# Four memory-projection chunks moved from the end of the expert stage to between its steps, and the window attention's fill, gate and split points reordered

**Profiler page.** How to read it: one execution, slowest core, us unless ns; L and a number is a source line. 1 busy time by engine, 2 the same in 40 slices (tenths; PEclk the granted TensorE clock), 3 DMA queues, 4 the chain that set the end, 5 groups by cost and what they waited for, 6 DMA issues and landing times.

```text
span 2537.7 us, 30048 instructions
## 1 busy us (share of the span) xinstructions
PE 2473.7 (97%) x12010; PEld 2019.3 (80%) x12010; DVE 1249.2 (49%) x1747; ACT 1110.3 (44%) x1706; POOL 886.2 (35%) x390
## 2 busy tenths in 40 slices
PE   8989999999999999999999999999999999999998
PEld 7778868888777888878788888777888878788886
DVE  2995468886586357372610111676466362510112
ACT  3344247775458374243422222466473253322222
POOL 4462110000232444432344344323444332444444
PEclk9999999999999999999999999999999999999999
DMA  6332359999321333332233233222333332233232
GB/s 221 92 88 72 109 188 394 394 383 333 99 67 51 98 93 100 116 108 75 77 98 125 92 93 99 76 59 67 100 95 97 108 108 75 92 94 122 83 100 83
DMA packets 220218, 318.76 MB, mean 126 GB/s; under 512 B 17200, under 2 KB 176048, under 8 KB 219952
## 3 DMA queue, kind: packets, MB, share of 16 engines
q1 hardware_dynamic: 202384, 286.34, 34.6%
q10 hardware_dynamic: 15536, 22.62, 2.6%
q0 software_dynamic: 2160, 7.89, 0.8%
HBM read 301.06 MB, written 15.75 MB: 125 GB/s over the span
## 4 chain that ended last, share of the span: by engine, by line
PE 84%; DVE 12%; ACT 2%; issue 1%; DMA 1%; POOL 0%; ACTq 0%; DVEq 0%; SPq 0%
PE ps L721 79%; PE ps L902 3%; PE ps L736 2%; DVE ix L2434 1%; DVE top L2432 1%; DVE stats L2301 1%; DVE ps L2220 1%; DVE rows L2378 1%; DVE x_lo L2214 1%; DVE pair_l L2611 1%; DVE rows L2381 0%; ACT sc L1977 0%; ACT pair_h L1853 0%; DVE sc L2776 0%; DVE nmax L2753 0%
## 5 line engine op out<-in xcount | busy, mean ns | idle before, releaser
L661 POOL TENSOR_TENSOR w_lo<-w_raw,w_hi 128x1024 fp32r<-128x1024 f32 x331 | 812.7, 2464 | 1316.4 <-ACT w_hi L1610 1316.3
L721 PE MATMUL ps<-x_hi,w_hi 128*128 128x512 f32 x1624 | 639.4, 394 | 14.1 <-DVE x_lo L2214 9.7
L721 PE MATMUL ps<-x_lo,w_hi 128*128 128x512 f32 x1624 | 633.0, 390 | 0.0
L721 PE MATMUL ps<-x_hi,w_lo 128*128 128x512 f32 x1624 | 632.7, 390 | 0.0
L1610 ACT ACTIVATE w_hi<-w_raw 128x1024 fp32r<-128x1024 f32 x331 | 342.4, 1053 | 457.5 <-PE ps L721 435.3
L721 PEld LDWEIGHTS ps<-x_hi,w_hi 128*128 128x128 f32 x1624 | 305.3, 188 | 85.0 <-issue 12.4
L721 PEld LDWEIGHTS ps<-x_lo,w_hi 128*128 128x128 f32 x1624 | 305.1, 188 | 64.4
L721 PEld LDWEIGHTS ps<-x_hi,w_lo 128*128 128x128 f32 x1624 | 305.5, 188 | 62.3 <-issue 0.5
L2911 DVE TENSOR_TENSOR fhd<-fsg,ps 128x512 f32<-128x512 f32 x44 | 30.1, 687 | 382.7 <-PE ps L721 382.7
L2611 DVE TENSOR_TENSOR pair_l<-pair_raw,pair_h 128x2048 fp32r<-128x2048 f32 x84 | 189.8, 2287 | 31.1 <-ACT pair_h L1853 31.1
L1853 ACT ACTIVATE pair_h<-pair_raw 128x2048 fp32r<-128x2048 f32 x84 | 157.9, 1911 | 2.8 <-ACT yb L1868 2.8
(11 more groups left out here) (434 smaller groups left out, 4197.2 us busy)
## 6 DMA issues: line engine op xcount, KB each, us to landing
w_raw<-in_w_in SPq DMA_DIRECT2D x102, 512.0 KB, 3.7
w_raw<-in_ffn_wi SPq DMA_DIRECT2D x88, 512.0 KB, 3.5
pair_raw<-in_w_gate SPq DMA_DIRECT2D x56, 512.0 KB, 6.2
pair_raw<-in_w_up SPq DMA_DIRECT2D x56, 512.0 KB, 7.9
pair_raw<-in_w_down SPq DMA_DIRECT2D x56, 512.0 KB, 7.1
w_raw<-in_ffn_wo SPq DMA_DIRECT2D x44, 512.0 KB, 3.5
w_raw<-in_w_out SPq DMA_DIRECT2D x24, 512.0 KB, 3.5
kv_raw<-in_ckv_w SPq DMA_DIRECT2D x20, 512.0 KB, 4.0
```

The costliest lines, as they stand in the source:

```text
L661: pool.tensor_tensor(w_lo[:, slot, :], w_raw[:, slot, :], w_hi[:, slot, :].bitcast(F32), ALU.subtract).then_inc(lo_done, 1)
L721: ins = pe.matmul(o, a, b, start=first, stop=last)
```

**Timings so far.**

- median of 3 runs: 2541.15 us (2539.49 to 2541.45)
- profiled execution: its time: 2539.49 us
- profiled execution: its span: 2537.7 us
- TensorE matmul busy: 2473.7 us (97%)
- VectorE, ScalarE, GpSimd busy: 1249.2, 1110.3, 886.2 us
- mean DMA rate: 126 GB/s
- mean granted TensorE clock: 0.997

**Task.**

```python
# first block: projection, sparse attention + SSD mixer, norm, then the experts
x = layer_norm(ALPHA * x + mixed, ln1_g[l], ln1_b[l])
ffn = hier_moe(x, w_route_group[l], b_route_group[l], w_route_expert[l],
               b_route_expert[l], w_gate[l], w_up[l], w_down[l])
x = layer_norm(ALPHA * x + ffn, ln2_g[l], ln2_b[l])
...
# second block, two layers (512 tokens, width 1024, memory of 256 rows)
def cross_attention(u, mem, cq_w, ckv_w, co_w):
    q = (u @ cq_w).reshape(B, S, CROSS_HEADS, CROSS_HEAD_DIM)
    k, v = jnp.split(mem @ ckv_w, 2, axis=-1)        # depends on mem and weights alone
    ...
def swa_sink_branch(q, k, v, sinks, cos, sin):
    q = apply_partial_rope(q.reshape(B, S, N_Q_HEADS, HEAD_DIM), cos, sin)
    ...
    scores = jnp.einsum('bnqhgd,bnjhd->bnhgqj', qb, kb).astype(jnp.float32) * (HEAD_DIM ** -0.5)
    ...
    probs = jax.nn.softmax(jnp.concatenate([scores, sink], axis=-1), axis=-1)[..., :-1]
    out = jnp.einsum('bnhgqj,bnjhd->bnqhgd', probs.astype(vb.dtype), vb)
```

**Change tried.** Chunks 22 to 25 run after steps 8, 10, 12 and 14 of the expert stage, each from the same buffer, whose loads are issued at units 6, 8, 10 and 12; six chunks are left for after the last step. Units 11 and 12 are stored beside steps 11 and 15, and unit 12 uses bank 7. The first gates' product moves from bank 4 to bank 7. Waits on the chunks' copies move, a wait of GpSimd on the last chunk is gone, and ScalarE waits for the norm's parameters ahead of unit 13. In the window attention three fill steps move from before the first transposes to later batches, the points at which ScalarE copies gates and splits weights change, and VectorE turns queries 3 and 4 before the first scores.

```diff
@@ -313,27 +313,27 @@
     tap_p = place("tap_p", [P, T], F32, 28)
     kv_front = [place(f"kv_front{i}", [P, SLAB], F32, 56 + 4 * i) for i in range(2)]
     kv_beside = place("kv_beside", [P, SLAB], F32, below + 32)
-    kv_tail = [place(f"kv_tail{i}", [P, SLAB], F32, 4 * i if i < 6 else below + 4 * i) for i in range(8)]
+    kv_tail = [place(f"kv_tail{i}", [P, SLAB], F32, 4 * i) for i in range(6)]
     kv_stage = [place(f"kv_stage{i}", [P, T], F32, early + 2 * i) for i in range(4)]
     kv_stage_yb = place("kv_stage_yb", [P, T], F32, 80)
     kv_stage_sel = place("kv_stage_sel", [P, T], F32, 84)
-    kv_stage_tail = [place(f"kv_stage_tail{i}", [P, T], F32, 48 + 2 * i) for i in range(4)]
+    kv_stage_tail = [place(f"kv_stage_tail{i}", [P, T], F32, 48 + 2 * i) for i in range(3)]
     kvs = nc.dram_tensor("kvs", (LAYERS, KV_UNITS // LAYERS, P, T), F32, kind="Internal").ap()
 
     def kv_slab(f):
 
         if f < 20:
             return kv_raw[f % 3]
-        return kv_front[f - 20] if f < 22 else kv_beside if f < 24 else kv_tail[f - 24]
+        return kv_front[f - 20] if f < 22 else kv_beside if f < 26 else kv_tail[f - 26]
 
     def kv_staged(u):
 
         if u < 10:
             return kv_stage[u % 4]
-        return kv_stage_yb if u == 10 else kv_stage_sel if u == 11 else kv_stage_tail[u - 12]
+        return kv_stage_yb if u == 10 else kv_stage_sel if u < 13 else kv_stage_tail[u - 13]
 
     Z_BANK = (2, 3, 6, 7)
-    KV_BANK = [7, 7, 7, 7, 7, 3, 7, 7, 7, 0, 7, 7, 0, 5, 6, 7]
+    KV_BANK = [7, 7, 7, 7, 7, 3, 7, 7, 7, 0, 7, 7, 7, 5, 6, 7]
     xb_h = place("xb_h", [P, 2, D], F32R, early + 16)
     xb_l = place("xb_l", [P, 2, D], F32R, early + 24)
     xs = nc.dram_tensor("xs", (BLOCKS * P, ROW), F32, kind="Internal").ap()
@@ -401,10 +401,10 @@
 
 
     BATCHES2 = len(UNITS2) // 2
-    FILL_FIRST = (4, 7, 3)
+    FILL_FIRST = (4, 5, 2)
 
     def fill_steps(b):
-        return 3 if b % 3 else 4
+        return 3 if b % 2 else 4
 
     assert sum(FILL_FIRST) + sum(fill_steps(b) for b in range(BATCHES2 - 1)) == KD * KD
 
@@ -412,8 +412,8 @@
 
         return 3 * (b // 2) + (2 if b % 2 == 0 else 3)
 
-    GATE_AT = (1, 3, 5, 8, 10, 12, 15, 17)
-    SPLIT_AT = (1, 2, 4, 6, 8, 11, 12, 16, 17)
+    GATE_AT = (1, 4, 6, 8, 11, 13, 15, 17)
+    SPLIT_AT = (3, 4, 7, 9, 12, 14, 16, 17)
 
     def width1(unit):
         return (unit[0] + 1) * P
@@ -611,7 +611,6 @@
             load_up(0, 1)
             load_kv(20)
             load_kv(21)
-            load_kv(22)
             load_up(1, 0)
             load_up(1, 1)
             for u in range(UNITS):
@@ -625,17 +624,19 @@
                 if u == 4:
                     for b in range(SPILL):
                         spilled.append(sync.value_load(spill_no[0:1, b:b + 1], min_val=0, max_val=GROUPS - 1))
-                if u == 8:
-                    kv_used(22)
-                    load_kv(23)
+                if u in (6, 8, 10, 12):
+                    f = 22 + (u - 6) // 2
+                    if f > 22:
+                        kv_used(f - 1)
+                    load_kv(f)
                 if u % PER_GROUP == 1 and 2 <= u // PER_GROUP + 1 < BLOCKS:
                     load_block(u // PER_GROUP + 1)
             pairs = 3 * UNITS
-            for f in range(24, 32):
-
-                i = (f - 24) // 2
+            for f in range(26, 32):
+
+                i = (f - 26) // 2
                 if f % 2 == 0:
-                    sync.wait_ge(pair_used if i == 2 else pair_lo, pairs - 6 + i + 1 if i < 3 else pairs)
+                    sync.wait_ge(pair_lo if i < 2 else pair_used, pairs - 6 + i + 1)
                 load_kv(f)
             sync.wait_ge(pair_lo, pairs)
             for l in range(LAYERS):
@@ -698,7 +699,6 @@
             for t in range(NT):
                 pool.indirect_dma_start(ysum[:, t, :], None, ys, bass.IndirectOffsetOnAxis(slot_no[:, t:t + 1], 0))\
                     .then_inc(gathered, 16)
-            pool.wait_ge(kv_full, 16)
             for n in range(N_FIRST, SLABS):
                 low(n % RING, n + 1)
 
@@ -930,8 +930,6 @@
                 early = range(2 * (NT - 1))
                 if banks_in_use:
                     pe.wait_ge(s["summed"], done.at("summed", NT - 1))
-                else:
-                    pe.wait_ge(kv_out, 14)
                 for t in range(NT - 1):
                     pe.wait_ge(s["normalised"], done.at("normalised", t + 1))
                     turn_tile(t, early)
@@ -939,8 +937,6 @@
                     pe.wait_ge(s["summed"], done.at("summed", NT))
                 pe.wait_ge(s["last_normalised"], done.at("last_normalised", 1))
                 turn_tile(NT - 1, early, "transposed")
-                if not banks_in_use:
-                    pe.wait_ge(kv_out, 16)
                 for t in range(NT):
                     turn_tile(t, range(early.stop, KD), "transposed" if t == NT - 1 else None)
                 done.passed(**NORM)
@@ -1198,13 +1194,12 @@
                            "first_rows" if t == NT - 1 else None)
                 pe.wait_ge(s["first_block"], done.at("first_block", 2))
                 turn_rows(0)
-                pe.wait_ge(kv_out, 11)
-                kv(22)
 
             def choose_first_gates():
                 pe.wait_ge(s["slots_ready"], done.at("slots_ready", 1))
+                pe.wait_ge(kv_out, 11)
                 for t in range(NT):
-                    mm(ps[:, 4, 0:PER_GROUP], sel[:, t, :], rows[:, t, D:ROW], t == 0, t == NT - 1,
+                    mm(ps[:, 7, 0:PER_GROUP], sel[:, t, :], rows[:, t, D:ROW], t == 0, t == NT - 1,
                        "first_gates" if t == NT - 1 else None)
 
             def turn_block(b):
@@ -1272,14 +1267,8 @@
                     gate_and_up(step, 0)
                 if step == 0:
                     choose_first_gates()
-                if step == 1:
-                    pe.wait_ge(s["first_gates_copied"], done.at("first_gates_copied", 1))
                 if step:
                     turn_hidden(step - 1)
-                if step == UNITS:
-                    beside = kv_steps(23)
-                    for _ in range(5):
-                        next(beside)
                 if step < UNITS:
                     gate_and_up(step, 1)
                     if step % PER_GROUP == 2 and step // PER_GROUP + 1 < BLOCKS:
@@ -1287,15 +1276,23 @@
                 if step:
                     down(step - 1)
                     free_pair()
+                if step in (8, 10, 12, 14):
+                    free_now()
+                    if step == 8:
+                        pe.wait_ge(s["first_gates_copied"], done.at("first_gates_copied", 1))
+                    if step == 12:
+                        pe.wait_ge(kv_out, 12)
+                    kv(22 + (step - 8) // 2)
             free_now()
-            for _ in beside:
-                pass
-            for f in range(24, 30):
-                kv(f)
-            pe.wait_ge(kv_out, 12)
+            kv(26)
+            kv(27)
+            stage_end(4)
+            kv(28)
+            kv(29)
+            pe.wait_ge(kv_out, 13)
             kv(30)
             kv(31)
-            stage_end(4)
+            pe.wait_ge(kv_out, 16)
 
 
             for l in range(LAYERS):
@@ -1669,6 +1666,8 @@
                 act.wait_ge(kv_full, u + 1)
                 if u >= 4:
                     act.wait_ge(kv_stored[u % 4], 16 * (u // 4))
+                if u == 12:
+                    act.wait_ge(kv_stored[11 % 4], 16 * (11 // 4 + 1))
                 act.activation(kv_staged(u)[:, :], ps[:, KV_BANK[u], :], ACT.Copy).then_inc(kv_out, 1)
                 act.wait_ge(kv_out, u + 1)
                 act.dma_start(kvs[u // 8, u % 8], kv_staged(u)[:, :]).then_inc(kv_stored[u % 4], 16)
@@ -1887,7 +1886,7 @@
             block_high(0)
             pair_high(3)
             act.wait_ge(s["first_gates"], done.at("first_gates", 1))
-            act.activation(xblk[:, 0, D:ROW], ps[:, 4, 0:PER_GROUP], ACT.Copy).then_inc(s["first_gates_copied"], 1)
+            act.activation(xblk[:, 0, D:ROW], ps[:, 7, 0:PER_GROUP], ACT.Copy).then_inc(s["first_gates_copied"], 1)
             for step in range(1, UNITS + 1):
                 u = step - 1
                 act.wait_ge(s["both_full"], done.at("both_full", u + 1))
@@ -1906,15 +1905,16 @@
                 if step + 1 < UNITS:
                     pair_high(pair_of(step + 1, 0))
                     pair_high(pair_of(step + 1, 1))
+                if step in (11, 15):
+                    kv_store(step // 4 + 9)
             block_store(BLOCKS - 1)
             assert slab.n == L_BASE, slab.n
-            kv_store(11)
             load_norm("ln2_g", "ln2_b", 0)
+            act.wait_ge(s["params_landed"], done.at("params_landed", 16 * 10))
             stage_end(4)
-            kv_store(12)
             kv_store(13)
-            normalise_tiles(beside=lambda: kv_store(14), in_banks=False)
-            kv_store(15)
+            kv_store(14)
```

(7 more changed lines are left out.)

**After the run.** Change in run time: +1.0%.

The changed kernel takes 2566.92 us (median of 4 runs, 2563.2 to 2568.36) against 2540.5 us: a ratio of 1.0101, 95% interval 1.0089 to 1.0114. It is 26.4 us slower, more than three times the 8 us that were forecast and outside the range. The profiled executions have spans of 2537.7 and 2562.7 us, 25.0 us apart.

A forecast was written before the change was run, and what follows sets the result against it. TensorE was taken to bound the kernel before and after; 12.6 (expert stage) - 3.5 (store, gather) - 1.0 (chunk copy) + 1 (clock) - 1 (attention) = +8 us, so 2549 us, range 2543 to 2554 us.

The forecast's parts named there:

- the attention: Window attention: reordering wins back waits of 1.22 and 0.39 us, less VectorE's bank reading; -0.5 a layer, -1 us in all.
- the direction: Whole kernel: the change makes it slower, chance 0.78; within 0.2% had 0.15, faster 0.07.
- main mechanism of the memory part: Expert stage: four chunks moved among steps where TensorE hardly idles add 4 x 3.6 = +14.4 us to the path.
- 14.4 less 0.8 us: Expert stage: four chunks add 14.4 us; two block ends get their store hidden behind a chunk, -0.8 us.
- the stage, 12.6 us forecast: Expert stage: ends about 12.6 us later, from +14.4 for chunks, -1.0 for pieces taken off, -0.8 at block ends.
- a gain of 1.0 us: Expert stage: taking away two pieces of 3.46 and 2.16 us, ahead of operands not ready, gains only 1.0 us.
- The restart at the lower clock: Tail: TensorE idles longer ahead of the second block and may restart at the lower clock, +1 us.
- -3.5 us was forecast: Tail: -3.5 us for store and gather, -1.0 for the last chunk copy, +1 for the clock.
- not 3.5: Tail: 1 MB less in DMA queues ahead of store and gather takes about 3.5 us off their 12.96.
- 1.0 us had been forecast: Tail: the last copy of a chunk, 0.49 us and its issue, leaves ScalarE's chain, -1.0 us.
- two small waits: Window attention of each layer: the reordering can win back waits of 1.22 and 0.39 us.

**Why the prediction was wrong.**

The prediction said slower and gave 2549 us, 8 us above the kernel before; the change cost 26.4 us. The measured cause is two losses of equal size that add up within the noise: with the moved memory chunks alone the kernel took 2553.48 us, with the attention's reordering alone 2553.5 us, each against 2541.06 us. The step of the prediction that failed is the attention's: it was forecast to win 1 us and lost 12.4 us alone, because TensorE waits 4.9 us in each of the two layers until VectorE has read the first scores. The second, smaller miss is the lower clock at the start of the expert stage.

**Right: the direction and the main mechanism of the memory part.** A chunk is the product with one 1024 x 128 slice of the memory projection's weights, 3.7 us of TensorE. TensorE is busy almost without gaps in the expert stage and has time to spare in the tail, where the chain runs through store, gather and norm. Chunks moved from the one to the other are added to the path. Between the copies of the first and fifth block the four chunks added 14.78 us, where 14.4 less 0.8 us had been forecast: they took 3.69, 3.71, 3.81 and 3.83 us (15.04 us), 0.74 us passed idle just ahead of them, and 1.0 us came back at the block ends.

**Mis-sized: the stage, 12.6 us forecast, 16.1 us measured (16.65 less 0.54 at its start).** Two of the four chunks had stood in front of operands that were not ready, one ahead of the stage's first products and one in its last step, and taking them away was counted as a gain of 1.0 us. The first gave back 0.54 us. But TensorE then stood idle for 2.9 us, the granted clock fell to 0.62 for the stretch from 374 to 378 us, which is partly the level of 1.2 GHz in place of 2.4, and the first products took 1.87 us more. The restart at the lower clock had been priced in the tail and not here. With that one chunk back in front of the first products the clock was 1.00 there and the kernel took 2548.16 us, 5.3 us less than with all four moved. The Trainium skill, "TensorE: Matmul & The Clock Gate", Part 1, says that an array which has stood idle is gated to half rate until it has been busy again; the trace agrees, with products 0.43 us apart behind the waits of 2.9 and 4.9 us and 0.23 us apart later. The chunks with the gaps ahead of them, less what the block ends gave back, came to 1.2 us more than forecast. The chunk of the last step gave back nothing when it left (66.57 us from the fifth copy to the last, before and after), since TensorE waits there for 2.0 us now.

**Near in sum, wrong in its parts: the tail.** -3.5 us was forecast, -4.1 us measured. The store fell by 2.8 us, but the last gather rose by 1.4 us, so the two gave 1.4 us and not 3.5. ScalarE no longer copies a chunk behind the last tile's statistics, and the first layer product starts 6.50 us after them in place of 7.67 us: 1.2 us, where 1.0 us had been forecast. The clock, counted as a loss of 1 us, was none: TensorE came back at the lower clock in the kernel before as well (granted 0.56 from 660 to 662 us). In the changed kernel the low stretch falls for the most part on the transposes ahead of the layer products (0.50 from 670 to 672 us), and the first 96 products and the gap among them took 22.7 us in place of 24.2 us. That the sum came near is luck: a store and a gather that gave 2.1 us too little stand against a clock that gave 2.5 us too much. No run takes these parts of the tail one by one.

**Wrong: the attention, -1 us forecast, +12.4 us measured alone.** The forecast took the reordering for a way to win back two small waits (1.22 and 0.39 us), and it named the right new wait, that for VectorE's reading of a bank of scores, but at about 1.1 us a layer (1.22 and 0.39 us less the 0.5 us that were to be won), where 4.9 us were measured. It did not follow VectorE's own order. Two query turns now stand ahead of its reading of the first scores, and TensorE does only four fill steps before it needs that reading. And it did not ask what else runs at that moment: the extra early split of weights lets GpSimd make two low parts in one piece, 5.15 us long, and VectorE's operations that fall on it take 2.46 and 2.71 us in place of 0.68 and 0.69. The Trainium skill, "GPSIMD Engine Reference", Key points, says that GpSimd shares its SBUF interfaces with VectorE and contends with instructions that have two SBUF inputs. The trace agrees: the slowed operations read two SBUF tiles, while the one with a PSUM input took 0.69 us beside GpSimd. The wait of 4.9 us, twice, and about 2 us a layer at the lower clock behind it, less the waits that the change did remove, is the loss. With the attention's reordering alone but GpSimd's double low part taken apart, the wait was 2.9 us and the kernel took 2549.6 us. With VectorE's old order and the double low part it was 3.15 us at another place and 2549.24 us. So each accounts for part of the loss, and neither alone for all of it. How much of the rest comes from the fill steps and gate copies that were moved too is not shown: they were changed in both of these runs.

**A theory of the result that fell.** In the changed kernel the loads of the chunks wait for their one buffer, the queue behind them stands still for over 10 us, and the DMA rate has a hole. It looked like the cause of a 2.9 us wait. With the loads issued two units (expert steps) later than in the memory part alone the rate in that stretch rose from 305 to 369 GB/s, the wait was still there, and the kernel took 4.5 us more; the chunks came late, for which TensorE waited 3.1 us in all. The expert weights kept their lead: ScalarE, which takes them first, waited for their loads 2.1 us in all in the changed kernel's expert stage and 1.1 us with the memory part alone.

**What to carry to other kernels.**

Work that fills a wait is free twice: it hides its own time, and it keeps TensorE's clock. Before filler is moved, ask what the engine will do in the hole (idle, 2.9 us here) and whether its new place has one; a gap-free stage charges it in full. Where an order of work is changed on one engine, walk the orders of the engines that it hands to, and look at what GpSimd runs in the same microseconds: a slower VectorE operation off the path becomes a wait on it.

**What the runs showed of the hardware.**

A TensorE wait of 2.9 us, and one of 4.9 us, was followed by products 0.43 us apart in place of 0.23 us, which cost up to 1.9 us and about 2 us beyond the wait itself. A wait of 2.0 us was followed by such products in the profile of the memory part alone and not in that of the changed kernel. VectorE's additions and multiplications over two SBUF tiles of 128x512 take 0.68 us alone and 2.45 to 2.71 us beside GpSimd's subtraction of 128x1024, nearly four times as long: each lost 1.8 to 2.0 us to a GpSimd instruction of 2.4 to 2.6 us.
